# Gate and up tiles with all rounded products before all remainder products, and two down tiles joined

## The diff under test

All rounded products of a tile (gate, then up) come first, then all its remainder products. The transposes of the next expert's tokens stand singly between the two kinds, in tiles 3 to 15. The first two down tiles do all their rounded products before their remainders; in the others the transposes of the tile before stand between the two kinds. VectorE takes the last part of the next tokens after tile 15.

```diff
-X_FIRST = 4
-D_FIRST = (FT - 4, FT // 2)
-X_STEPS = (4, 5, 6)
+X_TURNS = {3: (0,), 4: (1,), 5: (2, 3), 6: (4,), 7: (5,), 8: (6,), 9: (7, 8), 10: (9,), 11: (10,), 12: (11,),
+           13: (12, 13), 14: (14,), 15: (15,)}
+D_FIRST = FT - 4
+X_STEPS = (4, 6)
...
                 add_lows(FT - 1)
+                if e + 1 < EXPERTS:
+                    expert_tokens(e + 1, 2)
                 gated_up(FT - 1)
...
-            def split_product(out, n, v, cols, hl, b, part=None):
-                part = part or range(n)
+            def high_products(out, v, cols, hl, part):
                 for k in part:
                     pe.matmul(out, unit(w_hi, v)[:, k, cols], hl[:, k, :, :].rearrange("p a n -> p (a n)"),
                               start=k == 0, stop=False)
-                for k in part:
+            def low_products(out, n, v, cols, b):
+                for k in range(n):
                     op = pe.matmul(out[:, CAP:2 * CAP], unit(w_lo, v)[:, k, cols], b[:, k, :],
                                    start=False, stop=k == n - 1)
                 return op
...
-                    tile_of_gate_and_up(e, j)
-                    if j == X_FIRST:
-                        pe.wait_ge(y_ready, e * 4 + 1)
-                    if 0 <= j - X_FIRST < KT and e + 1 < EXPERTS:
-                        expert_transposes(e + 1, j - X_FIRST)
+                    gate_and_up_high(e, j)
+                    if e + 1 < EXPERTS:
+                        for i in X_TURNS.get(j, ()):
+                            if i == 0:
+                                pe.wait_ge(y_ready, e * 4 + 1)
+                            expert_turn(e + 1, i)
+                    gate_and_up_low(j)
...
                 for d in range(2):
                     wait_split(pe, e, 16 + d)
-                    down(d, 0, D_FIRST[d])
-                for d in range(KT):
-                    if d >= 2:
-                        wait_split(pe, e, 16 + d)
-                        pe.wait_ge(yT_ready, e * KT + (d - 1))
-                        op = down(d, 0, FT)
-                    else:
-                        pe.wait_ge(act_ready, e * 8 + 8)
-                        op = down(d, D_FIRST[d], FT)
-                    op.then_inc(down_ready, 1)
-                    if d >= 1:
-                        back(d - 1)
+                    down_high(d, 0, D_FIRST)
+                pe.wait_ge(act_ready, e * 8 + 8)
+                for d in range(2):
+                    down_high(d, D_FIRST, FT)
+                for d in range(2):
+                    down_low(d)
+                for d in range(2, KT):
+                    wait_split(pe, e, 16 + d)
+                    pe.wait_ge(yT_ready, e * KT + (d - 1))
+                    down_high(d, 0, FT)
+                    if d == 2:
+                        back(0)
+                    back(d - 1)
+                    down_low(d)
...
-                    tile_of_gate_and_up(e + 1, 0)
+                    gate_and_up_high(e + 1, 0)
                 back(KT - 1)
+                if e + 1 < EXPERTS:
+                    gate_and_up_low(0)
```

More of the change, by code:

```diff
@@ L1992, in _, with expert_turn @@
             op.then_inc(r_tr, 1)
-            def expert_transposes(n, k):
+            def expert_turn(n, i):
+                k, prompt = i // 2, i % 2
                 part = k // 3
@@ L1999, in expert_transposes @@
                 col = CAP * (k - k0)
-                if k == 0:
+                if i == 0:
                     pe.wait_ge(gathered, 32 * (n + 1))
-                if k == X_PARTS[2][1]:
+                if i == 2 * X_PARTS[2][1]:
                     pe.wait_ge(x_out, 3 * n + 1)
-                pe.transpose(bank(b, P, first=col), xg_s[:, P * k:P * k + P], ident[:, :])
-                op = pe.transpose(bank(b, P, first=col + CAP_S), xg_p[:, P * k:P * k + P], ident[:, :])
-                if k in (2, 5, 7):
+                if prompt:
+                    op = pe.transpose(bank(b, P, first=col + CAP_S), xg_p[:, P * k:P * k + P], ident[:, :])
+                else:
+                    op = pe.transpose(bank(b, P, first=col), xg_s[:, P * k:P * k + P], ident[:, :])
+                if i in (5, 11, 15):
                     op.then_inc(x_tr, 1)
-            def split_product(out, n, v, cols, hl, b, part=None):
-                part = part or range(n)
+            def high_products(out, v, cols, hl, part):
                 for k in part:
@@ L2019, in split_product, with gate_and_up_high @@
                 return op
-            def tile_of_gate_and_up(e, j):
-                b = 2 * (j % GU_PAIRS)
+            def gate_and_up_high(e, j):
                 for n in range(2):
@@ L2026, in tile_of_gate_and_up, with gate_and_up_low @@
                         wait_split(pe, e, v)
-                    op = split_product(bank(b + n, 2 * CAP), KT, v, slice(P * (j % 2), P * (j % 2) + P), x_hl, x_b)
+                    high_products(bank(2 * (j % GU_PAIRS) + n, 2 * CAP), v, slice(P * (j % 2), P * (j % 2) + P),
+                                  x_hl, range(KT))
+            def gate_and_up_low(j):
+                for n in range(2):
+                    op = low_products(bank(2 * (j % GU_PAIRS) + n, 2 * CAP), KT, j // 2 * 2 + n,
+                                      slice(P * (j % 2), P * (j % 2) + P), x_b)
                 op.then_inc(gu_ready, 1)
             pe.sem_inc(down_ready, KT)
-            for k in range(KT):
-                expert_transposes(0, k)
+            for i in range(2 * KT):
+                expert_turn(0, i)
             pe.wait_ge(first_units, LEAD)
@@ L2035, in _ @@
             pe.wait_ge(x_b_ready, 1)
-            tile_of_gate_and_up(0, 0)
+            gate_and_up_high(0, 0)
+            gate_and_up_low(0)
             for e in range(EXPERTS):
@@ L2055, in back, with down_high, down_low @@
                       .then_inc(y_tr, 1)
-                def down(d, k0, k1):
-                    return split_product(bank(4 + d % 2, 2 * CAP), FT, 16 + d, slice(0, P), act_hl, act_b,
-                                         range(k0, k1))
+                def down_high(d, k0, k1):
+                    high_products(bank(4 + d % 2, 2 * CAP), 16 + d, slice(0, P), act_hl, range(k0, k1))
+                def down_low(d):
+                    low_products(bank(4 + d % 2, 2 * CAP), FT, 16 + d, slice(0, P), act_b).then_inc(down_ready, 1)
                 pe.wait_ge(gu_added, e * FT + (FT - 1))
```

## The computation

```python
def one_expert(args):
    xc, wg, wu, wd = args
    a = xc @ wg
    b = xc @ wu
    return (jax.nn.silu(a) * b) @ wd
```

## The kernel as it stood

| of the profiled execution | value |
|---|---|
| device time, median of 3 runs | 2416.55 us |
| span of the profiled execution | 2413.6 us |
| TensorE matmuls (PE) | 2310.5 us, 96% |
| TensorE weight loads (PEld) | 2099.3 us, 87% |
| VectorE (DVE) | 1559.1 us, 65% |
| ScalarE (ACT) | 1355.6 us, 56% |
| rounded gate/up products, 4096 (mean of one) | 727.6 us (320 ns) |
| remainder gate/up products, 4096 (mean of one) | 372.8 us (234 ns) |

### One profiled run, no edit

How to read it: one execution, slowest core, us unless ns; L and a number is a source line. 1 busy time by engine, 2 the same in 40 slices (tenths; PEclk the granted TensorE clock), 3 DMA queues, 4 the chain that set the end, 5 groups by cost and what they waited for, 6 DMA issues and landing times.

```text
span 2413.6 us, 43505 instructions
## 1 busy us (share of the span) xinstructions
PE 2310.5 (96%) x17700; PEld 2099.3 (87%) x17700; DVE 1559.1 (65%) x2008; ACT 1355.6 (56%) x1930; POOL 482.8 (20%) x302
## 2 busy tenths in 40 slices
PE   7999999999999993999999999999999999999997
PEld 6887788888878983999999999999999999999996
DVE  5433343312233573788888888888888888888884
ACT  5024454423231231777767777777777776767773
POOL 1032212344430353110210210210110111111010
PEclk9999999999999996999999999999999999999999
DMA  8211111233353446788988988988988988988982
GB/s 204 53 40 27 30 30 32 64 97 91 101 175 118 140 145 216 231 292 293 311 288 293 316 288 294 316 286 295 315 285 297 313 286 295 302 290 291 302 290 69
DMA packets 398210, 506.87 MB, mean 210 GB/s; under 512 B 32658, under 2 KB 254505, under 8 KB 398032
## 3 DMA queue, kind: packets, MB, share of 16 engines
q1 hardware_dynamic: 390464, 478.91, 59.1%
q0 software_dynamic: 7568, 25.44, 5.2%
HBM read 478.94 MB, written 25.36 MB: 209 GB/s over the span
## 4 chain that ended last, share of the span: by engine, by line
PE 87%; DVE 5%; ACT 4%; issue 2%; DMA 1%; POOL 1%; SPq 0%; DVEq 0%; POOLq 0%
PE ps L2014 33%; PE ps L1680 25%; PE ps L2017 16%; PE ps L1914 4%; ACT w_hi L1125 2%; PE ps L1706 2%; DVE w_lo L560 2%; PE ps L1828 1%; PE ps L1838 1%; PE ps L2053 1%; PE ps L2004 1%; PE ps L2005 1%; PE ps L2054 1%; DMA m_raw<-in_w_in 0%; DVE act_f L1620 0%
## 5 line engine op out<-in xcount | busy, mean ns | idle before, releaser
L560 DVE TENSOR_TENSOR w_lo<-raw,w_hi 128x2048 bf16<-128x2048 f32 x380 | 867.2, 2285 | 157.4 <-ACT w_hi L1125 157.0
L1125 ACT ACTIVATE w_hi<-raw 128x2048 fp32r<-128x2048 f32 x384 | 731.8, 1907 | 0.0
L2014 PE MATMUL ps<-x_hl,w_hi 128*128 128x320 f32 x4096 | 727.6, 320 | 3.5 <-DVE x_hl L1601 3.5
L2014 PEld LDWEIGHTS ps<-x_hl,w_hi 128*128 128x128 f32 x4096 | 605.7, 189 | 4.2 <-issue 3.8
L2017 PE MATMUL ps<-x_b,w_lo 128*128 128x160 bf16 x4096 | 372.8, 234 | 0.0
L2014 PE MATMUL ps<-act_hl,w_hi 128*128 128x320 f32 x2048 | 339.9, 316 | 0.0
L2017 PEld LDWEIGHTS ps<-x_b,w_lo 128*128 128x128 bf16 x4096 | 271.3, 98 | 52.5 <-issue 0.2
L2014 PEld LDWEIGHTS ps<-act_hl,w_hi 128*128 128x128 f32 x2048 | 301.5, 188 | 1.4
L913 POOL DMA_INDIRECT y_out<-ye_p,idx_scatter x16 | 82.9, 5178 | 783.5 <-DVE ye_s L1641 783.5
L1144 ACT ACTIVATE lows<-ps 128x320 f32<-128x320 f32 x256 | 112.3, 439 | 201.9 <-PE ps L2017 201.9
L2017 PE MATMUL ps<-act_b,w_lo 128*128 128x160 bf16 x2048 | 169.5, 233 | 0.0
(11 more groups left out here) (247 smaller groups left out, 2717.0 us busy)
## 6 DMA issues: line engine op xcount, KB each, us to landing
raw<-in_w_g SPq DMA_DIRECT2D x64, 2048.0 KB, 9.5
raw<-in_w_u SPq DMA_DIRECT2D x64, 2048.0 KB, 9.7
raw<-in_w_d SPq DMA_DIRECT2D x64, 2048.0 KB, 10.3
m_raw<-in_w_in SPq DMA_DIRECT2D x48, 512.0 KB, 5.1
h_raw<-in_w_in SPq DMA_DIRECT2D x12, 512.0 KB, 4.2
m_w<-in_w_na SPq DMA_DIRECT2D x24, 256.0 KB, 2.8
m_w<-in_w_fo SPq DMA_DIRECT2D x24, 256.0 KB, 3.0
x_in<-in_x SPq DMA_DIRECT2D x10, 512.0 KB, 4.3
```

Source lines behind the costliest of these rows:

```text
L560: engine.tensor_tensor(unit(w_lo, v), raw_half(v), unit(w_hi, v).bitcast(F32), ALU.subtract)\
L1125: act.activation(unit(w_hi, w), raw_half(w), ACT.Copy).then_inc(hi_ready, 1)
L2014: pe.matmul(out, unit(w_hi, v)[:, k, cols], hl[:, k, :, :].rearrange("p a n -> p (a n)"), start=k == 0, stop=False)
```

## A guess before measuring

TensorE, busy 98 to 99%, was taken to set the time. About 1.3 us gained against 1.8 us lost gave 0.5 us slower per expert, times 15 or 16, about 7 us: 2422 us, range 2402 to 2436.

## On the chip

New time over old: 1.0063, so slower.

The changed kernel takes 2431.07 us (median of 4 runs, 2430.43 to 2431.68) against 2416.19 us before, in runs on the same chip. The ratio is 1.0063, with a 95% interval of 1.0049 to 1.0077: 14.9 us slower.

A forecast was written before the change was run, and what follows sets the result against it.

The forecast's parts named there:

- the two opposite terms: Per expert, the gate-and-up part gains about 1.3 us and the down part loses near 1.8 us.
- The loss in the down part: Down part: new TensorE waits, less the old wait mostly avoided and fewer changes of kind, lose near 1.8 us per expert.
- new wait for the last activations, behind 24 rounded products: Joined first two down tiles: TensorE needs the last activations at 1835.6, VectorE has them at 1836.41, a 0.8 us wait.
- wait for the first yT: Down part: the old 0.9 us TensorE wait for the first finished tile mostly goes, kept to 0.4 us.
- wait for the second yT: Ahead of the third down tile's remainders: transposes wanted about 1842.7, second yT ready near 1844; TensorE waits about 1 us.
- waits over the next two tiles: Down part, the two tiles after the third: TensorE waits some 0.9 us in all.
- fewer changes between rounded and remainder products: Down part: changes of kind that fall away save 0.2 us per expert.
- The second yT was to be late: Down part: first remainder sum 1.2 us later, ScalarE splits weights later; second yT moves from 1842.68 to near 1844.
- The gain in the gate part: Gate-and-up part: sixteen tiles with all rounded products before remainders gain about 1.3 us per expert.
- A bare tile: Gate-and-up tile without transposes: sixteen rounded and sixteen remainder products take about 3.49 us instead of 3.58 us.
- The transposes were to cost the same singly as in pairs: Gate-and-up tiles: transposes, 0.17 us a pair, cost about the same singly, with perhaps 0.2 us hidden in the change of kind.
- The strongest way to the other side: Down part: yT stalls do not form, the 1.3 us per expert remain, near 2396 us; faster overall was given 0.30.

## Afterwards

### Why the prediction was right, and what it mis-sized

The forecast was slower by about 7 us (2422 us) for a change that measured 14.9 us slower (2431.07 us). The direction held, and so did the two opposite terms and their causes; one term was mis-sized, and the close agreement of the other is partly luck.

**The main cause of the loss is that TensorE waits in the down part.** Joining the first two down tiles makes the second finished tile (yT) late, and its transposes, moved ahead of the third tile's remainder products, are wanted earlier. With only the down part of the change in the kernel before, it took 2443.0 us, 27.8 us more; with only the gate part it took 2402.9 us, 12.4 us less. The sum is 15.4 us. With the sums of yT moved ahead of the weight splits on ScalarE and VectorE, and TensorE's program untouched, the changed kernel fell from 2431.1 to 2409.9 us, so the waits for the second and later yT were worth 21 us.

**The loss in the down part was forecast at 1.8 us per expert and measured 1.74 us.** The terms behind it were less exact. The measured costs are by starts: the distance between two starts of instructions, less the same distance where nothing is waited for.

| step of the forecast | forecast | measured |
|---|---|---|
| new wait for the last activations, behind 24 rounded products | +0.8 us | +0.92 us |
| wait for the first yT | 0.9 to 0.4 us | 1.08 to 0.47 us |
| wait for the second yT | +1 us | +0.75 us |
| waits over the next two tiles | +0.9 us | +0.54 and +0.07 us |
| fewer changes between rounded and remainder products | -0.2 us | about 0 |

The forecast's terms as they stand add up to 0.8 - 0.5 + 1 + 0.9 - 0.2 = 2.0 us, not 1.8; with 2.0 us the net would have been 0.7 us per expert and about 2428 us. What was measured adds up to about 1.7 us. The waits for yT were put too high, the wait for the activations and the last term too low, and these errors nearly cancelled. The 0.2 us in the last row were saved, as an estimate from the 0.05 to 0.07 us of one change there and back, but pairs of transposes between the two kinds took them back: a later down tile takes 3.71 to 3.72 us, where it took 3.69 us.

The second yT was to be late because ScalarE takes the first sum before it splits the next weights, and VectorE adds the second sum behind its half of that split. It was: 3.48 us lay between the two yT, and 0.58 us with the sums moved ahead of the splits. The Trainium skill's page "TensorE: Matmul & The Clock Gate", section "Architectural detail: the array is 16× 32×32, not 1× 128×128", calls the queues of these two engines strictly first in, first out; the 0.58 us against 3.48 us agree with it.

That run gave 21 us where 17 us were expected from the bracketed idle times. These are too short as prices: the second yT's transpose started 0.86 us after the transpose ahead of it (1760.57 to 1761.43), against 0.11 us without a wait. The wait cost 0.75 us, with 0.59 us in the bracket.

The two halves of the down part share the blame. The joining alone cost 8.7 us, the transposes between the kinds alone 6.5 us, and 12.6 us came only from both together. With either alone the second yT's transposes waited for nothing.

**The gain in the gate part was the term that failed in size: 1.3 us per expert was forecast, 0.83 us measured.** It had two errors:
- A bare tile was to fall from 3.58 to 3.49 us. It fell from 3.57 to 3.50 or 3.52 us. The 0.09 us saved on the way to the remainders was right in size, but the return to the rounded products gives back more of it than was taken off: sixteen remainder products take 1.07 to 1.08 us to the next start, two sets of eight 1.04 to 1.06 us. Sixteen tiles saved about 1.0 us.
- The transposes were to cost the same singly as in pairs, with perhaps 0.2 us hidden in the change of kind. Nothing was hidden: a single one between the kinds cost about 0.09 us, the sixteen of them about 1.5 us, and the 8 old pairs had cost 1.4 us. With the singles moved behind the remainder products they cost 0.06 to 0.07 us and that kernel, with the old down part, fell from 2402.9 to 2397.4 us.

So 1.74 - 0.83 = 0.91 us per expert came out, where 1.8 - 1.3 = 0.5 us was forecast. The net was a small difference of two terms of more than 0.8 us each, so an error of 0.5 us in one of them nearly doubled it.

**The strongest way to the other side** was that the yT stalls would not form, at 2396 us. With the sums ahead of the splits they hardly formed, and the kernel took 2409.9 us. Two things are missing from the 2396 us: the gate part gains 0.5 us per expert less, and the waits for the last activations and for the first yT stayed, at 0.92 + 0.47 us where the old wait had cost 1.08 us.

What is not settled: why a single transpose costs 0.03 us more between rounded and remainder products than behind the remainders. Only the place was tried, and it decided.

### What to carry to other kernels

Price a change of order on the saturated engine twice: what it saves between the starts of its instructions, and when its results now reach the engines behind it, each of which works in its own fixed order. Here 0.83 us per expert was won in the gate part and 1.74 us lost in the down part. The gain could be had without the loss: the new gate order without the new down order, with single transposes behind the remainder products, a third bank for the down tiles and the first yT's transposes taken later, took 2382.8 us, 32 us less than the kernel before. Taking one wait away helps only if the next one isn't the same chain: a third bank, with the first transposes taken later, gave 14.6 us where the first yT was the only thing waited for in the down part, and a third bank gave nothing in the changed kernel (2429.9 us), where the wait for the second yT grew by as much. The Trainium skill's page "Perfetto Trace Analysis", section "Matmuls" under "Optimizing Tensor Performance", advises independent groups of matmuls to rotate through different PSUM banks, so that emptying one overlaps the next; the first of the two runs agrees with it, the second shows its limit.

### What the runs showed of the hardware that was not expected

- A wait costs more than its bracket shows: 0.92 us by starts with 0.66 us in the bracket, 0.75 with 0.59 us, 0.47 with 0.26 us.
- A change from rounded to remainder products and back costs 0.05 to 0.07 us in all, at each length of run that was tried: two sets of 8 + 8 products took 3.57 us, one of 16 + 16 took 3.50 to 3.52 us, and one of 32 + 32 took 6.97 us.
- A transpose of 128 columns, recorded with 0.27 us, cost far less by starts, and its price depended on its place: behind remainder products 0.06 to 0.07 us singly and 0.18 us for a pair, between rounded and remainder products about 0.09 us singly and 0.21 us for a pair.
- The share of time in which weight loads were recorded rose while the kernel became slower: from 93.8% to 95.8% of the 1200 us from 1100 us on, with matmuls at 98.9% and then 97.9%. With the gate part alone the weight loads stood higher still, at 96.9%, and that kernel was 12.4 us faster than the one before, with matmuls at the same 98.9%. So neither share ranked the three kernels.
